# Expert stage of a hybrid encoder kernel: 1024-column chunks, 512-column products, and a job's end inside the next job

## The chip, the cores and the metric

The kernel runs on one core of one Trainium2 chip. The metric is the device time of one execution in microseconds, lower is better. TensorE (PE) multiplies, VectorE (DVE) and ScalarE (ACT) do the elementwise work, and SyncE (SP) issues the transfers from HBM.

## The reference, cut to what matters

Two layers: a mixer of gated linear attention, then a feed-forward part, then a gated per-layer embedding. Layer 0 has a dense SwiGLU; layer 1 has eight experts of which each token takes two. There are 256 tokens of width 1024, and an expert's inner width is 3584. All numbers are float32.

```python
def swiglu(v, wg, wu, wd):
    return (jax.nn.silu(v @ wg) * (v @ wu)) @ wd

def moe_swiglu(v, w_router, wg, wu, wd):
    ...
    top_w, top_i = lax.top_k(probs, TOP_K)
    top_w = top_w / jnp.sum(top_w, axis=-1, keepdims=True)
    gates = jnp.sum(jax.nn.one_hot(top_i, N_EXPERTS, dtype=jnp.float32) * top_w[..., None], axis=-2)
    y = jnp.zeros(v.shape, jnp.float32)
    for e in range(N_EXPERTS):
        y = y + gates[..., e:e + 1] * swiglu(v, wg[e], wu[e], wd[e]).astype(jnp.float32)
    return y.astype(v.dtype)
```

## The kernel before

**Split products.** Each float32 factor is split into a high part, rounded to the matmul type fp32r, and a low part, which is the remainder. `three` makes three products of such pairs: high x high, high x low, low x high (lines 483 to 485). Weights come in units of 1 MB (128 partitions x 2048 numbers). SyncE loads unit n into `ring`, which has 6 slots, once unit n - 6 has been split (`load`, L383). ScalarE rounds it into the high half of `W`, which has 3 slots, once PE is done with unit n - 3 (`high`, L819); VectorE writes the low half (`low`, L1159) and counts `split_ready`, on which PE waits.

**A job** is one expert with up to 128 of its tokens. There are eight, in a loop on each engine. The tokens' rows are gathered by products with a 0/1 matrix `PICK` (`gather`, L690) and rounded into `VH` (ScalarE, L992) and `VL` (VectorE, L1510), transposed: 8 blocks of 128 inner rows x 128 tokens. They are the stationary factor. The inner width is worked through in 14 steps of 256 columns (`FG`). A step has three units: gate and up, whose 8 blocks of 256 columns go through 24 products of 256 columns each, and down, 2 blocks x 2 halves x 3 = 12 products of 512 columns. In HBM a row of a gate or up unit is 256 numbers, 1 KB; a row of a down unit is 1024 numbers, 4 KB.

**Within a step** PE makes gate f, turns step f - 1 (two transposes, L720), makes up f, then down f - 1. ScalarE takes the silu of gate into `SG` (L1003), VectorE multiplies by up into `HS` (L1525). After the turn ScalarE rounds into `HH` (L1009) and VectorE makes the remainder `HL` (L1529). Gate and up use banks 4 to 7 in two halves, the turns banks 2 and 3, and the output banks 0 and 1.

**The end of a job** runs in one piece: last turn, last down, the gather of the next job, then the output is split into `YH` and `YL` (L1042, L1559), scattered to the 256 tokens by products with `PICKT` into banks 4 to 7 (L763, L764), and VectorE adds it to the residual `h`, times the gate (L1567). The next job's first product writes bank 4 and waits for the first of these adds.

Each engine runs its own program in order, so the order of the work is the order of the code; the semaphores only hold it back. After the stage the per-layer embedding follows (`ple`): PE multiplies `PH`, then the norm of `h` is turned (L507).

Of the kernel before, what the change touches and what calls it, by code (L numbers as in the profile page):

```python
# [6 lines left out]
F32 = mybir.dt.float32  # L7
# [20 lines left out]
FG = 256  # L28
RING = 6
# [117 lines left out]
def trunk_kernel(nc, x, p, w_in, gla_wg2, gla_bg, hg_lb_logits, gla_onorm, hg_onorm, w_out, norm_mix,  # L147
# [3 lines left out]
    with ctx:  # L151
# [140 lines left out]
        e_gate = sem("exp_gate_full")  # L292
        e_up = sem("exp_up_full")
        e_silu = sem("exp_silu")
        e_hid = sem("exp_hidden")
        e_ht_full = sem("exp_hiddenT_full")
        e_hh = sem("exp_hiddenT_high")
        e_ht = sem("exp_hiddenT")
        e_down = sem("exp_down_done")
# [8 lines left out]
        NG = FF_EXPERT // FG  # L308
        assert ND % 2 == 1 and NG % 2 == 0 and (3 * NG) % RING == 0
# [23 lines left out]
        def rows(s):  # L333

            return [W[:, s, i, :].rearrange("p (k n) -> p k n", k=2) for i in range(2)]

# [25 lines left out]
        def _(sp):  # L362
# [53 lines left out]
            def job_loads(e, j):  # L416
                def gate(f, n, i):
                    load(UE + n, gate_v[:, bass.ds(e, 1), :, bass.ds(f * FG, FG)].rearrange("p e k f -> p (e k) f"),
                         3 * NG * j + RING * i)

                def up(f, n, i):
                    load(UE + n, up_v[:, bass.ds(e, 1), :, bass.ds(f * FG, FG)].rearrange("p e k f -> p (e k) f"),
                         3 * NG * j + RING * i)

                def down(f, n, i):
                    load(UE + n, down_v[:, bass.ds(e, 1), bass.ds(f, 1), :, :].rearrange("p e g k n -> p (e g k) n"),
                         3 * NG * j + RING * i)

                gate(0, 0, 0)
                up(0, 1, 0)  # L430
                with sp.Fori(0, NG // 2 - 1) as i:
                    for c in range(2):
                        f = 2 * i + 1 + c
                        gate(f, 2 + 3 * c, i)
                        up(f, 3 + 3 * c, i)
                        down(f - 1, 4 + 3 * c, i)
                gate(NG - 1, 3 * NG - 4, 0)
                up(NG - 1, 3 * NG - 3, 0)
                down(NG - 2, 3 * NG - 2, 0)
                down(NG - 1, 3 * NG - 1, 0)  # L440

            job_loads(0, 0)
            sp.wait_ge(table_ready, 1)
            nj = NE + nc.sync.value_load(JT[0:1, 15:16], min_val=0, max_val=NJMAX - NE)
            with sp.Fori(1, nj) as j:
                job_loads(nc.sync.value_load(JT[0:1, bass.ds(j, 1)], min_val=0, max_val=NE - 1), j)
            for n, u in enumerate(TAIL):
                load(UE + n, source(u), 3 * NG * nj)
# [24 lines left out]
        def _(pe):  # L473
# [222 lines left out]
            def job(j):  # L696
                base = NG * j
                further = 3 * NG * j
# [5 lines left out]
                def gate_or_up(f, half, which, n, on, wait, gathering=False):  # L704
                    if wait:
                        pe.wait_ge((e_silu, e_hid)[which], base + f - 1)
                    w = cols(split(n, on))
# [5 lines left out]
                    last.then_inc((e_gate, e_up)[which], 1)  # L713

                def turn(f, half, wait):
                    pe.wait_ge(e_hid, base + f + 1)
                    if wait:
                        pe.wait_ge(e_ht, base + f - 1)
                    for k in range(2):
                        last = nc.tensor.transpose(psum[2 + half][:, k * P:(k + 1) * P],  # L720
                                                   HS[:, half, k * P:(k + 1) * P], ident)
                    last.then_inc(e_ht_full, 1)

                def down(f, half, n, on, first=False, final=False):
                    pe.wait_ge(e_ht, base + f + 1)
                    w = rows(split(n, on))
                    for k in range(2):
                        for c in range(2):
                            last = three(psum[c][:, :], parts((HH, HL), ALL, half, slice(k * P, (k + 1) * P)),
                                         parts(w, ALL, k, slice(c * 512, (c + 1) * 512)),  # L730
                                         first and k == 0, final and k == 1)
                    last.then_inc(e_down, 1)

                def step(f, half, n, on, wait, turn_wait=True, first=False):

                    gate_or_up(f, half, 0, n, on, wait)
                    turn(f - 1, 1 - half, turn_wait)
                    gate_or_up(f, half, 1, n + 1, on, wait)
                    down(f - 1, 1 - half, n + 2, on, first)

                pe.wait_ge(scat_done, 4 * j + 1)
                gate_or_up(0, 0, 0, UE, further, False, gathering=True)
                pe.wait_ge(scat_done, 4 * j + 2)
                gate_or_up(0, 0, 1, UE + 1, further, False)
                pe.wait_ge(scat_done, 4 * j + 4)
                pe.wait_ge(pickT_ready, j + 1)
                step(1, 1, UE + 2, further, False, turn_wait=False, first=True)
                step(2, 0, UE + 5, further, True, turn_wait=False)
                with pe.Fori(1, NG // 2 - 1) as i:
                    step(2 * i + 1, 1, UE + 2, further + RING * i, True)  # L750
                    step(2 * i + 2, 0, UE + 5, further + RING * i, True)
                gate_or_up(NG - 1, 1, 0, UE + 3 * NG - 4, further, True)
                turn(NG - 2, 0, True)
                gate_or_up(NG - 1, 1, 1, UE + 3 * NG - 3, further, True)
                down(NG - 2, 0, UE + 3 * NG - 2, further)
                turn(NG - 1, 1, True)
                down(NG - 1, 1, UE + 3 * NG - 1, further, final=True)
                gather(j + 1)
                pe.wait_ge(ys_ready, j + 1)
                for t in range(NT):  # L760
                    for c in range(2):
                        bank, place = psum[4 + 2 * t + c][:, :], PICKT[:, t * P:(t + 1) * P]
                        mm(bank, place, YH[:, c * 512:(c + 1) * 512], start=True, stop=False)  # L763
                        mm(bank, place, YL[:, c * 512:(c + 1) * 512], start=False, stop=True).then_inc(scat_full, 1)  # L764

            def ple(L, base, further, jobs=0):
                first = 0 if L else 4
                if L:
                    pe.wait_ge(gathered, 2 * jobs + 2)
# [880 lines left out]
```

## Time and profile before

| | us |
|---|---|
| median of 3 runs | 1813.82 |
| runs from, to | 1813.68, 1814.48 |
| the profiled execution's span | 1813.0 |
| PE busy | 1710.6 |
| VectorE busy | 1368.3 |
| ScalarE busy | 1106.4 |
| a job, between two equal products | 130.14 |

The span is 0.8 us below the median of the runs. The profile has the start and length of each instruction, what an idle engine waited for, the TensorE clock that was granted, and the packets of the transfers. Ends of products are modelled: a product of 256 columns is shown 0.28 us long while the next starts after 0.12. The pace is therefore read from starts.

### The profile page before, as it was taken

How to read it: one execution, taken by the hardware profiler on the slowest of the kernel's cores; microseconds unless marked ns; L12 is line 12 of the kernel's file. 1: busy time of each engine (PE TensorE's matmuls, PEld its weight loads, DVE VectorE, ACT ScalarE, POOL GpSimd, SP SyncE). 2: the span in 40 equal slices, each digit the busy share in tenths (PEclk: the TensorE clock that was granted, in tenths of full speed). 3: DMA queues.
4: the chain of work that ended last, by engine and by line, in shares of the span. 5: the costliest groups of instructions: out<-in, count | busy, mean ns of one | idle time of the engine just before them, and what ended most of it. 6: DMA issues, size and time to landing. Idle time of an engine off the chain costs nothing.

```text
span 1813.0 us, 31453 instructions
## 1 busy us (share of the span) xinstructions
PE 1710.6 (94%) x12137; PEld 1617.3 (89%) x12137; DVE 1368.3 (75%) x1403; ACT 1106.4 (61%) x1210; POOL 126.5 (7%) x160
## 2 busy tenths in 40 slices
PE   7989799999998977999999999999999999999997
PEld 7978789998898867998998998998998998999997
DVE  5587844545458796788888888888888888888884
ACT  5543443345545244777777777777777777777764
POOL 0036300000002640000000000000000000000000
PEclk9986999999999598999999999999999999999999
DMA  9620245555453013799998998998998998998980
GB/s 324 200 67 1 89 144 187 185 185 162 125 181 114 1 36 128 259 364 328 329 363 302 353 361 300 357 361 296 360 361 297 361 360 300 358 361 297 362 306 24
DMA packets 344746, 446.32 MB, mean 246 GB/s; under 512 B 8044, under 2 KB 311800, under 8 KB 344696
## 3 DMA queue, kind: packets, MB, share of 16 engines
q1 hardware_dynamic: 344696, 445.61, 73.1%
q8 instruction: 36, 0.59, 0.1%
q14 instruction: 14, 0.11, 0.0%
HBM read 444.54 MB, written 1.05 MB: 246 GB/s over the span
## 4 chain that ended last, share of the span: by engine, by line
PE 62%; DVE 4%; ACT 1%; issue 1%; DVEq 0%; ACTq 0%
PE bank L483 19%; PE bank L484 18%; PE bank L485 18%; PE bank L690 2%; PE bank L720 1%; PE bank L572 1%; PE bank L585 1%; PE bank L507 1%; DVE X L1237 0%; DVE X L1341 0%; DVE VL L1510 0%; DVE X L1250 0%; DVE h L1567 0%; ACT VH L992 0%; DVE X L1260 0%
## 5 line engine op out<-in xcount | busy, mean ns | idle before, releaser
L1159 DVE TENSOR_TENSOR W<-ring,W 128x2048 fp32r<-128x2048 f32 x421 | 963.1, 2290 | 311.9 <-ACT W L819 311.3
L819 ACT ACTIVATE W<-ring 128x2048 fp32r<-128x2048 f32 x421 | 806.6, 1917 | 257.2 <-PE bank L485 254.1
L483 PE MATMUL bank<-W,VH 128*128 128x256 f32 x1792 | 516.4, 288 | 7.0 <-DVE h L1567 7.0
L485 PE MATMUL bank<-W,VL 128*128 128x256 f32 x1792 | 507.6, 283 | 0.0
L484 PE MATMUL bank<-W,VH 128*128 128x256 f32 x1792 | 507.4, 283 | 0.0
L483 PEld LDWEIGHTS bank<-W,VH 128*128 128x128 f32 x1792 | 343.5, 192 | 12.4 <-issue 8.6
L484 PEld LDWEIGHTS bank<-W,VH 128*128 128x128 f32 x1792 | 344.1, 192 | 3.7
L485 PEld LDWEIGHTS bank<-W,VL 128*128 128x128 f32 x1792 | 343.5, 192 | 0.0
L483 PE MATMUL bank<-W,HH 128*128 128x512 f32 x536 | 210.9, 393 | 8.1 <-DVE HL L1529 8.1
L484 PE MATMUL bank<-W,HH 128*128 128x512 f32 x536 | 210.0, 392 | 0.0
L485 PE MATMUL bank<-W,HL 128*128 128x512 f32 x536 | 208.6, 389 | 0.0
L483 PE MATMUL bank<-XH,W 128*128 128x256 f32 x624 | 176.6, 283 | 0.0
L484 PE MATMUL bank<-XL,W 128*128 128x256 f32 x624 | 176.6, 283 | 0.0
L485 PE MATMUL bank<-XH,W 128*128 128x256 f32 x624 | 176.6, 283 | 0.0
L483 PE MATMUL bank<-W,XH 128*128 128x256 f32 x512 | 147.4, 288 | 9.5 <-DVE XL L1190 9.5
L484 PE MATMUL bank<-W,XH 128*128 128x256 f32 x512 | 146.3, 286 | 0.0
L485 PE MATMUL bank<-W,XL 128*128 128x256 f32 x512 | 146.2, 285 | 0.0
L483 PEld LDWEIGHTS bank<-W,HH 128*128 128x128 f32 x536 | 101.1, 189 | 27.7 <-issue 9.9
L483 PEld LDWEIGHTS bank<-XH,W 128*128 128x128 f32 x624 | 119.8, 192 | 0.8 <-issue 0.4
L485 PEld LDWEIGHTS bank<-W,HL 128*128 128x128 f32 x536 | 100.7, 188 | 21.9
L484 PEld LDWEIGHTS bank<-XL,W 128*128 128x128 f32 x624 | 119.8, 192 | 0.4
L485 PEld LDWEIGHTS bank<-XH,W 128*128 128x128 f32 x624 | 119.8, 192 | 0.0
(234 smaller groups left out, 2011.4 us busy)
## 6 DMA issues: line engine op xcount, KB each, us to landing
ring<-in_w_exp_gate_dram SPq DMA_DIRECT2D x112, 1024.0 KB, 5.1
ring<-in_w_exp_up_dram SPq DMA_DIRECT2D x112, 1024.0 KB, 5.8
ring<-in_w_exp_down_dram SPq DMA_DIRECT2D x112, 1024.0 KB, 5.4
ring<-in_w_in_dram SPq DMA_DIRECT2D x34, 1024.0 KB, 5.8
ring<-in_w_dense_gate_dram SPq DMA_DIRECT2D x11, 1024.0 KB, 5.3
ring<-in_w_dense_up_dram SPq DMA_DIRECT2D x11, 1024.0 KB, 5.3
ring<-in_w_dense_down_dram SPq DMA_DIRECT2D x11, 1024.0 KB, 5.0
ring<-in_w_out_dram SPq DMA_DIRECT2D x8, 1024.0 KB, 5.4
```

Of the source, the lines that this page charges most:

```text
L483: mm(out, left[0], right[0], start=start, stop=False, skip_group_check=True)
L484: mm(out, left[0], right[1], start=False, stop=False, skip_group_check=True)
L485: return mm(out, left[1], right[0], start=False, stop=stop, skip_group_check=True)
L507: last = mm(psum[first_bank + b][:, kk * T + t * P:kk * T + (t + 1) * P], h[:, t, k * P:(k + 1) * P], SCALE[:, t, :], start=True, stop=True)
L572: last = mm(psum[4 + n % 4][:, c * P:(c + 1) * P], k_ap, q_ap, start=True, stop=True)
L585: last = mm(o, masked_scores(L, n)[:, c * P:(c + 1) * P], V[:, s, head * P:(head + 1) * P], start=(part == 0 and c == 0), stop=(part == 1 ...
L690: last = mm(psum[2 + k // 4][:, (k % 4) * P:(k % 4 + 1) * P], part[:, t, k * P:(k + 1) * P], PICK[:, t, :], start=(t == 0 and part is NH), ...
L720: last = nc.tensor.transpose(psum[2 + half][:, k * P:(k + 1) * P], HS[:, half, k * P:(k + 1) * P], ident)
L819: fn(W[:, n % SPLIT_RING, 0, :], ring[:, n % RING, :], ACT.Copy).then_inc(high_ready, 1)
L1159: tt(W[:, s, 1, :], ring[:, n % RING, :], W[:, s, 0, :].bitcast(F32), ALU.subtract).then_inc(split_ready, 1)
```

## The change

- **Chunks.** The inner width is cut into three chunks of 1024 columns and one of 512 (`WIDE`, `CHUNKS`). A gate or up unit of a wide chunk holds 2 blocks x 1024 columns (4 KB rows), of the narrow one 4 blocks x 512 (2 KB rows). There are still 42 units a job.
- **Products.** Each gate or up product has 512 columns. Gate uses banks 4 and 5, up banks 6 and 7; `SG`, `HS`, `HH` and `HL` are used at their full 2 x 512 columns.
- **Order.** PE: gate c, turn c - 1 (8 transposes, 4 for the last chunk), up c, down c - 1 (4 units, 2 for the last chunk).
- **A job's end.** Its last chunk's turn and down, the split of y, the scatter and the adds stand inside the next job; the scatter is in two halves over banks 2 and 3. Job 0 stands ahead of the loop without these parts, and what is left of the last job comes after it (`last_job_end`, `last_scatter`). The gather for the next job stands ahead of the last down of a job, and `PICK` is transposed in the middle of it.
- **Waits.** One semaphore `used_up` counts the units that PE has used; ScalarE waits on it for each unit.

```diff
+WIDE = 1024
+CHUNKS = FF_EXPERT // WIDE
+PER_JOB = 42
...
+        def place_in_job(i, first):
+            return i if first and i < 8 else i - 2
...
+                wide(gate_v, 0, 0)
+                wide(up_v, 0, 4)
+                if not first:
+                    down(before, 12, 8, 2)
+                wide(gate_v, 1, 10)
+                wide(up_v, 1, 14)
+                down(e, 0, 18, 4)
+                wide(gate_v, 2, 22)
+                wide(up_v, 2, 26)
+                down(e, 4, 30, 4)
+                narrow(gate_v, 34)
+                narrow(up_v, 36)
+                down(e, 8, 38, 4)
...
-                    for k in range(KD):
-                        if gathering and k == KD // 2:
-                            pe.wait_ge(gathered, 2 * j + 2)
-                        last = three(psum[4 + 2 * half + which][:, 0:FG], parts((VH, VL), ALL, k), parts(w, ALL, k),
-                                     k == 0, k == KD - 1)
+                            for half in range(2 if c < CHUNKS else 1):
+                                last = three(psum[banks + half][:, :], parts((VH, VL), ALL, k),
+                                             parts(w, ALL, kk, slice(half * 512, (half + 1) * 512)),
+                                             k == 0, k == KD - 1)
+                        last.then_inc(used_up, 1)
...
                 pe.wait_ge(gathered, 2 * j + 1)
+                gate_or_up(0, 0, 0, gathering=True)
+                if not first:
+                    turn(CHUNKS, 4 * j)
+                gate_or_up(1, 0, 4)
+                if not first:
+                    down([place(8), place(9)], 4 * j, further, CHUNKS)
+                gate_or_up(0, 1, 10)
+                turn(0, 4 * j + 1)
+                gate_or_up(1, 1, 14)
+                pe.wait_ge(e_ht, 4 * j + 1)
+                if not first:
+                    pe.wait_ge(pickT_ready, j)
+                    pe.wait_ge(ys_ready, j)
+                    scatter(0, (2, 3))
+                down_of(0, 18)
+                if not first:
+                    pe.wait_ge(scat_done, 4 * j + 2)
+                    scatter(1, (2, 3))
+                gate_or_up(0, 2, 22)
+                if not first:
+                    pe.wait_ge(scat_done, 4 * j + 4)
+                turn(1, 4 * j + 2)
+                gate_or_up(1, 2, 26)
...
+                down_of(1, 30)
+                gate_or_up(0, 3, 34)
                 pe.wait_ge(pickT_ready, j + 1)
+                turn(2, 4 * j + 3)
+                gate_or_up(1, 3, 36)
+                pe.wait_ge(e_ht, 4 * j + 3)
                 gather(j + 1)
+                down_of(2, 38)
...
+                def split_high(i):
+                    if first and i in (8, 9):
+                        return
+                    n = place_in_job(i, first)
+                    act.wait_ge(used_up, further + n - 2)
                     high(UE + n, turns)
...
+                for i in (35, 36, 37, 38):
+                    split_low(i)
+                dve.wait_ge(e_hh, 7 * j + 6)
+                turned_low(0)
+                turned_low(1).then_inc(e_ht, 1)
+                split_low(39)
+                split_low(40)
                 gather_low(j + 1)
...
+            def last_job_end(nj):
+                pe.wait_ge(gathered, 2 * nj + 2)
+                turn(CHUNKS, 4 * nj)
+                down([-2, -1], 4 * nj, PER_JOB * nj, CHUNKS)
+
+            def last_scatter(nj):
+                pe.wait_ge(pickT_ready, nj)
+                pe.wait_ge(ys_ready, nj)
+                scatter(0, (2, 3))
+                scatter(1, (0, 1))
```

PE at the end of a job, before: the scatter (its eight products), and the jump back. The names are output bank, then the two factors.

```order
L763 MATMUL bank4<-YH,PICKT 128x512 [waits exp_y_split]
L764 MATMUL bank4<-YL,PICKT 128x512
L763 MATMUL bank5<-YH,PICKT 128x512
L764 MATMUL bank5<-YL,PICKT 128x512
L763 MATMUL bank6<-YH,PICKT 128x512
L764 MATMUL bank6<-YL,PICKT 128x512
L763 MATMUL bank7<-YH,PICKT 128x512
L764 MATMUL bank7<-YL,PICKT 128x512
L794 ISA
L794 COMPARE_AND_BRANCH
```

PE in the changed kernel, inside the next job: the end of the last up unit of chunk 1, the first half of the scatter, and the first down unit of chunk 0.

```order
L501 MATMUL bank7<-W,VL 128x512
L735 MATMUL bank2<-YH,PICKT 128x512 [waits exp_y_split,pickT_ready,exp_hiddenT]
L736 MATMUL bank2<-YL,PICKT 128x512
L735 MATMUL bank3<-YH,PICKT 128x512
L736 MATMUL bank3<-YL,PICKT 128x512
L494 REGISTER_ALU [waits exp_hiddenT]
L499 MATMUL bank0<-W,HH 128x512 [waits split_ready]
L500 MATMUL bank0<-W,HH 128x512
```

The scatter moved from the end of the job to between units 17 and 18 of the next, and its second half (the same rows, waiting on the adds of the first) to between units 21 and 22.

VectorE at the end of a job, before: the adds to `h` stand together, behind the remainders of the gathered rows and ahead of one remainder of weights.

```order
L1510 SCALAR_TENSOR_TENSOR VL<-bank3,RC,VH 128x128 x3
L1565 REGISTER_ALU [waits gate_ready]
L1567 SCALAR_TENSOR_TENSOR h<-bank4,GATE,h 128x512 [waits scatter_full]
L1567 SCALAR_TENSOR_TENSOR h<-bank5,GATE,h 128x512 [waits scatter_full]
L1565 REGISTER_ALU
L1567 SCALAR_TENSOR_TENSOR h<-bank6,GATE,h 128x512 [waits scatter_full]
L1567 SCALAR_TENSOR_TENSOR h<-bank7,GATE,h 128x512 [waits scatter_full]
L1157 REGISTER_ALU
L1159 TENSOR_TENSOR W<-ring,W 128x2048 [waits high_ready]
```

VectorE in the changed kernel, in the stretch of units 20 to 23: one wide instruction between each two remainders of weights.

```order
L1243 TENSOR_TENSOR W<-ring,W 128x2048 [waits high_ready]
L1607 REGISTER_ALU
L1609 SCALAR_TENSOR_TENSOR h<-bank2,GATE,h 128x512 [waits scatter_full]
L1241 REGISTER_ALU
L1243 TENSOR_TENSOR W<-ring,W 128x2048 [waits high_ready]
L1607 REGISTER_ALU
L1609 SCALAR_TENSOR_TENSOR h<-bank3,GATE,h 128x512 [waits scatter_full]
L1241 REGISTER_ALU
L1243 TENSOR_TENSOR W<-ring,W 128x2048 [waits high_ready]
L1656 REGISTER_ALU
L1657 REGISTER_ALU [waits exp_silu]
L1620 TENSOR_TENSOR HS<-bank6,SG 128x512 [waits exp_unit_used]
```

The adds moved into the stream of weight remainders, one per unit.

## Rows read from the trace of the kernel before

**Rows 1.** The page, part 1: busy time, share, instructions of each engine.

```profile
PE 1710.6 (94%) x12137; PEld 1617.3 (89%) x12137; DVE 1368.3 (75%) x1403; ACT 1106.4 (61%) x1210; POOL 126.5 (7%) x160
```

**Rows 2.** Windows: length, PE, PEld, DVE, ACT, POOL busy (instructions), clock, DMA share, GB/s.

```profile
715.00:1800.00 1085.00, 1065.12 (x7565) 1002.13 (x7565) 912.13 (x791) 772.12 (x699) 0.00 (x0) 0.99 0.94 321
858.44:988.58 130.14, 128.13 (x911) 120.33 (x911) 111.11 (x89) 94.43 (x84) 0.00 (x0) 1.00 0.99 338
```

**Rows 3.** Waits, 860 to 1760 us (seven job ends): total us, times, longest.

```profile
PE bank L483 <- DVE HL L1529: 7.1, 7, 1.0
PE bank L483 <- DVE h L1567: 6.0, 6, 1.0
```

**Rows 4.** Chain of waits at one job's end: start us, us, what.

```profile
977.94 0.39 ACT HH L1009
978.36 0.44 DVE HL L1529
...
981.92 3.54 PE bank L690 x32
...
987.79 0.67 DVE h L1567
```

**Rows 5.** Timeline of PE inside a job: start us, length, instruction.

```profile
1000.39 0.40 PE L483 MATMUL bank<-W,HH 128*128 128x512 f32 x1
...
1003.14 0.28 PE L483 MATMUL bank<-W,VH 128*128 128x256 f32 x1
...
1005.89 0.28 PE L485 MATMUL bank<-W,VL 128*128 128x256 f32 x1
...
1006.35 0.28 PE L484 MATMUL bank<-W,VH 128*128 128x256 f32 x1
```

**Rows 6.** Timeline at the end of the last job.

```profile
1762.40 0.39 PE L485 MATMUL bank<-W,HL 128*128 128x512 f32 x1
...
1762.83 1.09 ACT L1042 ACTIVATE YH<-bank 128x512 fp32r<-128x512 f32 x2 [1.83 <-PE bank L485]
...
1768.57 2.72 DVE L1567 SCALAR_TENSOR_TENSOR h<-bank,GATE,h 128x512 f32<-128x512 f32 x4
```

**Rows 7.** Groups by shape in one job, 858.44 to 988.58: busy us, mean ns.

```profile
L1159 DVE TENSOR_TENSOR W<-ring,W 128x2048 fp32r<-128x2048 f32 x42 | 96.1, 2290 | 16.6 <-ACT W L819 16.5
L819 ACT ACTIVATE W<-ring 128x2048 fp32r<-128x2048 f32 x42 | 80.6, 1919 | 18.4 <-PE bank L485 18.4
...
L992 ACT ACTIVATE VH<-bank,RC 128x128 fp32r<-128x128 f32 x8 | 2.3, 369 | 1.3 <-PE bank L690 1.3
...
L1003 ACT ACT_TABLE_LOAD x1 | 1.3, 1283 | 0.0
L1559 DVE TENSOR_TENSOR YL<-bank,YH 128x512 fp32r<-128x512 f32 x2 | 1.3, 680 | 0.0
```

**Rows 8.** Transfers: packets at 886 to 888, at 898 to 900, and an issue.

```profile
DMA packets 681, 0.70 MB, mean 349 GB/s; under 512 B 0, under 2 KB 681, under 8 KB 681
q1 hardware_dynamic: 681, 0.70, 110.3%
...
DMA packets 217, 0.74 MB, mean 371 GB/s; under 512 B 14, under 2 KB 43, under 8 KB 217
q1 hardware_dynamic: 217, 0.74, 101.2%
...
ring<-in_w_exp_up_dram SPq DMA_DIRECT2D x112, 1024.0 KB, 5.8
```

**Rows 9.** A wait of PE before a norm is turned, and the window behind it.

```profile
700.29 4.95 PE L507 MATMUL bank<-SCALE,h 128*128 128x128 f32 x29 [3.08 <-DVE SCALE L1169]
...
700.00:705.00 5.00, 4.71 (x29) 4.71 (x30) 3.62 (x6) 3.28 (x6) 0.00 (x0) 0.66 0.07 23
```

**Rows 10.** Timeline: the first product of job 0 and of job 1.

```profile
726.47 0.56 PE L483 MATMUL bank<-W,VH 128*128 128x256 f32 x1
...
858.44 0.38 PE L483 MATMUL bank<-W,VH 128*128 128x256 f32 x1 [1.00 <-DVE h L1567]
```

**Rows 11.** DMA queues between 1120 and 1760 us (one line), and the instruction queue in the whole span.

```profile
q1 hardware_dynamic: 162354, 217.34, 99.3%
...
q8 instruction: 36, 0.59, 0.1%
```

More of the change, by code:

```diff
@@ L414, in _ @@
             down_v = w_exp_down[0].rearrange("e (g k p) n -> p e g k n", p=P, k=2)
[L416 to L440, printed above, removed]
@@ L442, in _, with job_loads, wide, narrow @@
-            job_loads(0, 0)
+            def job_loads(e, before, j, first=False):
+                def wide(view, c, i):
+                    for u in range(4):
+                        load(UE + place_in_job(i + u, first),
+                             view[:, bass.ds(e, 1), 2 * u:2 * u + 2, c * WIDE:(c + 1) * WIDE]
+                             .rearrange("p e k f -> p (e k) f"), PER_JOB * j)
+                def narrow(view, i):
+                    for u in range(2):
+                        load(UE + place_in_job(i + u, first),
+                             view[:, bass.ds(e, 1), 4 * u:4 * u + 4, CHUNKS * WIDE:FF_EXPERT]
+                             .rearrange("p e k f -> p (e k) f"), PER_JOB * j)
+                def down(of, g, i, count):
+                    for u in range(count):
+                        load(UE + place_in_job(i + u, first),
+                             down_v[:, bass.ds(of, 1), g + u, :, :].rearrange("p e k n -> p (e k) n"), PER_JOB * j)
+                wide(gate_v, 0, 0)
[11 more added lines that the diff above has]
+                down(e, 8, 38, 4)
@@ L443, in _ @@
+            expert = lambda j: nc.sync.value_load(JT[0:1, bass.ds(j, 1)], min_val=0, max_val=NE - 1)
+            job_loads(0, None, 0, first=True)
             sp.wait_ge(table_ready, 1)
@@ L694, in gather, with turn @@
                         last.then_inc(gather_full, 1)
-            def job(j):
-                base = NG * j
-                further = 3 * NG * j
-                pe.wait_ge(gathered, 2 * j + 1)
+            def turn(c, ready):
+                pe.wait_ge(e_hid, ready)
+                for m in range(8 if c < CHUNKS else 4):
+                    last = nc.tensor.transpose(psum[2 + m // 4][:, (m % 4) * P:(m % 4 + 1) * P],
+                                               HS[:, m // 4, (m % 4) * P:(m % 4 + 1) * P], ident)
+                last.then_inc(e_turned, 1)
@@ new lines, in down @@
+            def down(units, ready, further, c, first_of_job=False):
+                pe.wait_ge(e_ht, ready)
+                for u, n in enumerate(units):
+                    w = rows(split(UE + n, further))
+                    for k in range(2):
+                        m = 2 * u + k
+                        for half in range(2):
+                            last = three(psum[half][:, :], parts((HH, HL), ALL, m // 4, slice((m % 4) * P, (m % 4 + 1) * P)),
+                                         parts(w, ALL, k, slice(half * 512, (half + 1) * 512)),
+                                         first_of_job and m == 0, c == CHUNKS and m == 3)
+                    last.then_inc(used_up, 1)
@@ L715, in turn @@
[L715 to L744, printed above, removed]
@@ L793, in _ @@
                     nj = NE + nc.tensor.value_load(JT[0:1, 15:16], min_val=0, max_val=NJMAX - NE)
-                    with pe.Fori(0, nj) as j:
+                    job(0, first=True)
+                    with pe.Fori(1, nj) as j:
                         job(j)
-                    ple(1, UE, 3 * NG * nj, nj)
+                    ple(1, UE, PER_JOB * nj, nj)
         def both_ways(t, offset, m, step):
```

342 lines of the change are left out of this document (214 added, 128 removed).

## The prediction, made blind

> **What bounds the kernel now.** I read the page's busy shares first: TensorE (PE) is busy for 94% of the span [rows 1]. Then the stages: from 715 to 1800 us the eight expert jobs run, 60% of the span, with PE busy for 1065 of 1085 us; every other engine has room [rows 2]. One job is the stretch between two starts of the same product, 130.14 us. The list of waits then says that PE almost never waits inside a job: about 1.0 us for `HL` and 1.0 us for the adds to `h`, once per job each [rows 3]; the chain at a job's end shows both in place [rows 4]. So the reader is to see a job paced by products, with one seam of 2 us. What a change is worth here is how much product time and how much seam it takes, and whether the weight pipeline (load, ScalarE's rounding, VectorE's remainder) can feed the faster pace.
>
> **Pace of a product.** Starts of products of 512 columns run from 1000.39 to 1003.14, twelve in 2.75 us: 0.2292 each. The next 24, of 256 columns, start from 1003.14 to 1005.89, 23 steps: 0.1196 each, 2.87 us for a unit of weights [rows 5]. Two of 256 columns take 10.0 ns more than one of 512. Check on the whole job: 28 gate and up units x 2.87 = 80.36; 14 down units x 2.75 = 38.50; 14 turns (two transposes each), about 0.22 each by the gap between 1005.89 and 1006.35 less two steps, = 3.08; the two transposes of `PICK` 0.22; gather 3.54 [rows 4]; scatter 8 x 0.229 = 1.83; the two waits 2.0. Together 129.5; 0.6 remains unexplained and I keep it.
>
> The Trainium skill (TensorE: Matmul & The Clock Gate, Back-to-back issue gap) gives an isolated spacing of columns over 2.4 GHz plus 2.5 ns; by it halving the count would save 336 x 2.5 ns = 0.8 us a job where the rows give 3.4, and the result would be about 20 us later. The measured spacing decides.
>
> **Part 1: gate and up products of 512 columns.** Per job 672 products become 336: 336 x 10.0 ns = 3.36 us off PE's path. All 42 units now cost 2.75: 115.50. The form (stationary 128 x 128, 512 fp32r columns moving) is that of the down product, so its pace is read, not guessed.
>
> **Part 2: turns in groups.** 28 transposes a job as before, in groups of 8, 8, 8 and 4 instead of 14 pairs. Each pair delays the product behind it; a transpose alone may cost half of a pair's 0.22 (3.08 a job), at the least about 0.07 (2.0). I take 2.7, nearer to the row.
>
> **Part 3: the seam.** The last chunk's turn, down, rounding of y, scatter and adds move into the next job. The work stays (gather 3.54, scatter 1.83, `PICK` 0.22) but the 2.0 us of waits should go, if other products cover them. The wait for `HL` becomes: hidden rows ready, four units of up products (11 us) before the down. The adds follow a scatter and PE runs four down units (11 us) before it needs the bank. The gather's eight roundings on ScalarE, 2.3 us [rows 7], and as much on VectorE lie beside four down units. All covered. A steady job is then 115.50 + 2.7 + 0.22 + 3.54 + 1.83 + 0.6 = **124.4 us**, 5.7 less.
>
> **Does the weight pipeline follow?** ScalarE may round unit m once PE is done with m-3. The hand-off PE to ScalarE is 0.20 (the last product's slot ends at 1762.63, ScalarE starts at 1762.83 [rows 6]); then 1.92, 0.1, 2.29 on VectorE, 0.1 to PE [rows 7]: 4.6 us against two units of PE, 5.5. Slack 0.9. Into that go the wide instructions: one of 512 columns occupies VectorE 0.6 to 0.7 (adds: four in 2.72 [rows 6]; `YL` 0.68 long [rows 7]) and the code puts at most one between two roundings, save two after unit 38, where PE makes a turn and the gather follows. VectorE needs 2.2 + 0.6 = 2.8 to 2.9 per unit against 2.75, so six units in a row with an insert fall behind by 0.1 each; the two half scatters, 0.9 us each on PE, fall into the same stretch and give it back. ScalarE: 1.92 + 0.55 = 2.5. VectorE's whole job is about 109 us of 124 (42 x 2.2 = 92 and some 17 of the rest). I price it at nothing, upper bound under rival A.
>
> **Loads.** 28 units a job change from 1 KB to 4 KB rows (four of them to 2 KB). Between 886 and 888 us only 1 KB packets move: 681 in 110.3% of 32 engine-us, 52 ns each, at 349 GB/s. At 898 to 900 mostly 4 KB packets: 32.4 engine-us less 43 x 0.052 leave 30.2 for 174, 174 ns each, so a third more bytes per engine time [rows 8]. The faster job needs 42 units = 44.04 MB in 124.4 us = 354 GB/s, and 381 inside a run of products. At the old packets' 349 the loads would be the limit; at 4 KB (256 packets are 2.8 us of 16 engines at 100%, 2.5 at the 110% that the rows reach) they are not, and a load has about 14 us from a free slot to its use against 5.8 us to land [rows 8]. Bounds: strided 4 KB rows cost something between the two rows; even if 28 cost 3.0 us and 14 cost 2.8, a job's loads are 123.2 us, under 124.4. Hidden at either end: zero, and DMA's share falls from 0.99.
>
> **The end of the stage.** After the last job one turn, two down units and the scatter have nothing behind which to hide. Rounding of unit 44 starts 0.2 after PE's last product, 1.92, then `HH` 0.6; VectorE is in its remainder until 4.4, then `HL` 0.6, hand-off 0.14: PE's down starts 5.2 us after, with 4.5 idle. Then 5.5 us of down. Idle of 3.08 us before 700.29 was followed by a granted clock of 0.66 in the next 5 us, 3.4 of them at 1.2 GHz [rows 9]: I add 1.8. Then `YH`, `YL`, PE's ple products 2.9, scatter, four adds 2.7: the last add ends 6.3 us after the down. From there to the end the code is as before; PE is idle for 2.6 us instead of 0.4 before the last norm's products, so half the price of a slow stretch, 0.8.
>
> **Sum.** The first product of job 0 starts at 726.47 [rows 10]; job 0 took 131.97 until 858.44, 1.83 over a steady one (it begins at 1.2 GHz). After: 124.4 + 1.83 - 5.5 - 0.33 - 1.83 (no down, turn, scatter of a job before) = 118.6. Seven more: 870.8. That is 1715.9. Down from 1721.1, with the clock 1728.4, last add 1734.7 against 1768.57 + 2.72 = 1771.29 [rows 6]: 36.6 earlier, less 0.8 = 35.8. Span 1813.0 - 35.8 = 1777.2. The runs' median is 0.8 above the span: **1778.0 us**.
>
> **Rivals.** *A: the weight pipeline slips.* Where ScalarE and VectorE both have an insert on the same unit's way, the way is 4.6 + 0.5 + 0.6 = 5.7, over 5.5. It holds if idle time on the two is not where it is needed. For: slack is only 0.9, and ScalarE already waits for PE for each unit, VectorE for ScalarE. Against: inserts on ScalarE fall ahead of the release, not after it, and a job's two table loads on ScalarE (1.28 each [rows 7]) leave the loop. At 0.2 us x 10 places x 8 jobs it costs 16: 1794; at 0.4, 1810 is its end.
>
> *B: PE's code comes late at the jump back (ends slower).* The job's body on PE grows from about 870 to 1200 instructions, counting a weight load with each product, that is from 3.4 to 4.7 blocks of 16 KB. If the first block must be fetched again at each jump, PE stands still until it lands; the price is between 0 and the 5.8 us that a load takes under this traffic. Seven jumps x 5.8 = 41, more than the 35.8: 1819. It decides from 5.1 us a jump. Against: between 1120 and 1760 us the queue list has the data queue alone and no instruction packet, while PE jumped back over 3.4 blocks [rows 11]; 36 packets in all are the code once.
> The Trainium skill (Runtime: NRT & Kernel Launch, Instruction fetch mechanics) says that a taken branch outside a window of two blocks forces such a fetch; the trace shows none at 3.4 blocks, so the rule as stated does not hold here.
>
> *C: the waits go, the pace does not change* (the new products keep 2.87 per unit, since their weights change banks each three products): 3.4 x 8 back, 1805. Against: down products do just that at 2.75.
>
> **Chances.** Forecast 0.68 (1771 to 1787: transposes 0 to 6 less, the leftover 5 less, clock 2.6 less or 3 more, small waits); A 0.15; C 0.03; B 0.06; still faster than 1770, 0.03; something unseen 0.05, half of it slower. The range runs from 1770 to 1799. About 0.2% is what a measurement of this kernel can tell from no change: faster 0.89, same 0.03, slower 0.08.
>
> **What would show it.** Steady job 124.4 between equal products; starts 0.229 apart in gate and up; no PE wait on `HL`, `h` or `W` inside a job, one of about 4.5 us after the last; DMA share nearer 0.9 with mostly 4 KB packets; ScalarE's table loads gone from the jobs. Wrong if PE waits on line 1243's `W` in each job (A), if instruction packets appear in the stage with PE idle on issue (B), or if gate products start 0.239 apart (C).

## The result, and the profile after

| | before | after |
|---|---|---|
| median of 4 runs, us | 1814.15 | 1769.95 |
| runs from, to | 1813.68, 1816.38 | 1768.6, 1771.72 |
| span of the profiled execution | 1813.0 | 1769.2 |
| a steady job | 130.14 | 123.17 |

The ratio is 0.9752, with a 95% interval from 0.9738 to 0.9766. The change takes 44.2 us off where 35.8 were forecast: right in sign and in kind, and 8 us too small. The result lies 0.05 us below the low end of the range.

The page of the changed kernel, part 1 (as [rows 1]) and, of its part 3, the two queues of [rows 11]:

```profile
PE 1674.7 (95%) x9449; PEld 1479.3 (84%) x9449; DVE 1360.8 (77%) x1291; ACT 1078.9 (61%) x1083; POOL 126.3 (7%) x160
...
q1 hardware_dynamic: 180856, 445.61, 70.7%
q8 instruction: 42, 0.69, 0.2%
```

PE has 2688 products fewer, 336 in each of eight jobs, and is still the engine that sets the time. The windows answer to [rows 2]: the stage from the first job to its last product, and one job.

```profile
715.00:1707.00 992.00, 988.72 (x4595) 825.32 (x4596) 878.53 (x648) 722.59 (x539) 0.00 (x0) 0.99 0.95 350
834.28:957.46 123.18, 123.18 (x576) 102.76 (x575) 110.12 (x75) 90.79 (x67) 0.00 (x0) 1.00 0.97 358
```

In one job PE is busy for all of 123.18 us. The seam is gone, and the list of waits between 860 and 1715 us (as [rows 3]) says so as well:

```profile
ACT W L866 <- PE bank L501: 219.3, 290, 1.7
DVE W L1243 <- ACT W L866: 87.4, 179, 1.4
PEld bank L499 <- DVE W L1243: 4.8, 1, 4.8
PE bank L499 <- DVE HL L1599: 4.6, 1, 4.6
```

PE waits once, for `HL`, and its weight load waits in the same place, behind the last job. ScalarE waits for PE 290 times and VectorE for ScalarE 179 times: the weight pipeline is driven by PE and never holds it up.

The chain of waits (as [rows 4]): a turn and the gather in job 1, the small turn in job 2 (jobs are counted from 0), and the first products behind the gather of job 7 (start, length):

```profile
947.59 0.87 PE bank L716 x8
953.93 3.52 PE bank L706 x32
979.33 0.44 PE bank L716 x4
...
1692.97 3.52 PE bank L706 x32
1696.49 0.29 PE bank L499
...
1699.10 0.23 PE bank L501
...
1705.22 0.23 PE bank L501
```

From the gather at 953.93 to that at 1692.97 are six jobs, 739.04 us: 123.17 each. The groups of eight transposes are new, 0.87 us. The last lines hold the step that failed. The ten products between 1696.78 and 1699.10 are 0.232 apart, the 27 up to 1705.22 are 0.2267. ScalarE's roundings in job 0, one a unit, show the second pace in an independent way (timeline of ScalarE):

```profile
734.50 1.92 ACT L866 ACTIVATE W<-ring 128x2048 fp32r<-128x2048 f32 x1 [0.85 <-PE bank L501]
737.22 1.92 ACT L866 ACTIVATE W<-ring 128x2048 fp32r<-128x2048 f32 x1 [0.80 <-PE bank L501]
739.94 1.92 ACT L866 ACTIVATE W<-ring 128x2048 fp32r<-128x2048 f32 x1 [0.80 <-PE bank L501]
742.66 1.92 ACT L866 ACTIVATE W<-ring 128x2048 fp32r<-128x2048 f32 x1 [0.80 <-PE bank L501]
744.60 1.28 ACT L1060 ACT_TABLE_LOAD   x1
```

A unit takes 2.72 us, 12 x 0.2267, where the forecast took 2.75 from [rows 5]. Those twelve products stood directly behind products of another form. The last line is a table load that stays in job 0.

The end of the stage, chain of waits (as [rows 6]) and then two windows, the second of them around the last norm's products:

```profile
1707.26 0.25 PE bank L501
1707.53 1.92 ACT W L866
...
1711.68 0.70 DVE HL L1599
...
1712.50 0.79 PE bank L499
1713.28 0.43 PE bank L500
...
1717.55 0.43 PE bank L501
1717.98 0.32 PE bank L499
...
1726.42 0.75 DVE h L1609
```

```profile
1712.00:1718.00 6.00, 5.50 (x13) 4.34 (x14) 0.36 (x1) 0.00 (x0) 0.00 (x0) 0.50 0.05 18
1730.00:1737.00 7.00, 5.96 (x38) 5.96 (x39) 5.07 (x10) 5.04 (x11) 0.00 (x0) 0.76 0.00 0
```

The down units start 5.0 us after the last product, and the granted clock is 0.50, the lower of its two levels, for the next 5.5 us. Eleven products are 0.43 apart, and the two units take 8.3 us (1712.50 to 1720.8) in place of 5.5.

### The profile page after: what moved, and what is told of

It is laid out like the page before. It is cut to its first block, busy times and chain, and to the rows that moved or that the text cites. A ratio compares the mean times of both kernels' runs of the same rounds, so it can differ in the third digit from the quotient of the medians.

```text
span 1769.2 us, 24821 instructions
## 1 busy us (share of the span) xinstructions
PE 1674.7 (95%) x9449; PEld 1479.3 (84%) x9449; DVE 1360.8 (77%) x1291; ACT 1078.9 (61%) x1083; POOL 126.3 (7%) x160
## 4 chain that ended last, share of the span: by engine, by line
PE 61%; DVE 4%; ACT 1%; issue 1%; DVEq 0%; ACTq 0%
PE bank L499 18%; PE bank L501 18%; PE bank L500 18%; PE bank L706 2%; PE bank L716 1%; PE bank L601 1%; PE bank L588 1%; PE bank L523 1%; DVE X L1321 1%; DVE X L1425 1%; DVE X L1334 0%; ACT W L866 0%; PE bank L735 0%; PE bank L736 0%; DVE X L1344 0%
## 5 line engine op out<-in xcount | busy, mean ns | idle before, releaser
L499 PE MATMUL bank<-W,VH 128*128 128x512 f32 x896 | 352.8, 394 | 0.5 <-DVE W L1243 0.5
L501 PE MATMUL bank<-W,VL 128*128 128x512 f32 x896 | 350.1, 391 | 0.0
L500 PE MATMUL bank<-W,VH 128*128 128x512 f32 x896 | 349.7, 390 | 0.0
L501 PEld LDWEIGHTS bank<-W,VL 128*128 128x128 f32 x896 | 168.8, 188 | 35.6
L499 PEld LDWEIGHTS bank<-W,VH 128*128 128x128 f32 x896 | 169.0, 189 | 35.2 <-issue 0.9
L500 PEld LDWEIGHTS bank<-W,VH 128*128 128x128 f32 x896 | 169.0, 189 | 34.2
```

The costliest lines, as they stand in the source:

```text
L499: mm(out, left[0], right[0], start=start, stop=False, skip_group_check=True)
L500: mm(out, left[0], right[1], start=False, stop=False, skip_group_check=True)
L501: return mm(out, left[1], right[0], start=False, stop=stop, skip_group_check=True)
```

## The experiments

Each set of kernels had runs of the kernel before beside it on the same chip (1815.25, 1814.33, 1814.21 and 1815.66 us). All diffs are against the changed kernel, and the changed kernel itself ran twice more as a control, in the second set and the third:

> The changed kernel itself, as the partner of the three others on this chip: 1770 within 3 us, jobs 123.17 us apart.

> The changed kernel itself once more, as the partner of the run above: 1770 within 2 us.

It gave 1770.05 us (ratio 0.9753 [0.9737, 0.9769]) and 1769.66 (0.9750 [0.9737, 0.9764]), with steady jobs of 123.13 and 123.17.

**The rows of the loads (e1).** Gate and up units of the wide chunks hold 8 blocks of 256 columns again, 1 KB rows. A unit then holds other weights than its products take it for; what is multiplied changes, not how much.

```diff
-                             view[:, bass.ds(e, 1), 2 * u:2 * u + 2, c * WIDE:(c + 1) * WIDE]
+                             view[:, bass.ds(e, 1), :, c * WIDE + u * FG:c * WIDE + (u + 1) * FG]
```

> The changed kernel, but each wide gate and up unit is fetched as 8 blocks of 256 columns in 1 KB rows (24 of 42 units a job); the weights then lie elsewhere in the slot than the products assume, so the expert output is other numbers at the same work. Theory (PE sets the pace, the row length is hidden): a job stays at 123.2 us and the run within 2 us of the changed kernel's 1770, since 24 units at 3.0 us, 4 at about 2.8 and 14 at 2.6 are 120 us of loads. Rival (the 4 KB rows are what makes the job faster): the loads' 3.0 us replaces PE's 2.72 in the runs of gate and up units, ScalarE waits on the ring, and a job takes 125 us or more: 1785 or later.

1769.54 us, ratio 0.9746 [0.9729, 0.9762], the same as the changed kernel, with jobs of 123.17. Its window of one job:

```profile
834.00:957.00 123.00, 123.00 (x575) 102.57 (x575) 109.95 (x75) 90.81 (x67) 0.00 (x0) 1.00 1.04 357
```

The queue's share rises from 0.97 to 1.04 and PE stays busy throughout. The 4 KB rows give nothing to the time. The 357 GB/s are a mean over units of all three row lengths. In a stretch with 1 KB packets alone the queue moves 349, as the forecast read in [rows 8], where the changed kernel moves 380 in the same stretch:

```profile
1103.00:1125.00 22.00, 22.00 (x99) 18.22 (x98) 20.12 (x12) 17.55 (x13) 0.00 (x0) 1.00 1.10 349
```

PE does not wait here either. By these rates the loads fall behind by about 0.7 MB in the 22 us, an estimate; the ring holds six units of 1 MB, and between 860 and 1700 us SyncE still waits for a free slot ahead of 286 loads (287 in the changed kernel), so the loads keep their lead. The rate of 1 KB rows was read rightly; that it would be the limit was not.

**Half the columns again (e2), and for up alone (e9).** Each product of 512 columns is written as two of 256; everything else stays. In e9 only those of up are, `range(1 + which)`. The two halves of a bank are begun one after the other, which changes what is summed; the work is the same in number and form.

```diff
+                                for q in range(2):
+                                    last = three(psum[banks + half][:, q * FG:(q + 1) * FG], parts((VH, VL), ALL, k),
+                                                 parts(w, ALL, kk, slice(half * 512 + q * FG, half * 512 + (q + 1) * FG)),
+                                                 k == 0, k == KD - 1)
```

> The changed kernel with each 512-column product of gate and up made as two of 256 columns. Theory (the pace of long runs of wide products is 0.2267, which the forecast took as 0.2292): 336 pairs a job at 2 x 0.1196 instead of 0.2267, 12.5 ns each, 4.2 us a job, 33.6 in all: 1803. Rival (the forecast's 10.0 ns was right and the 8 us come from elsewhere): 27 us more, 1797. Second rival (narrow products ran at 0.1196 only because of the work around them): starts are not 0.12 apart.

> The changed kernel with only the up products made as two of 256 columns. The job's body on PE is then 1537 instructions, 6.0 blocks of 16 KB, between the changed kernel's 4.7 (no instruction packet between 1000 and 1700 us) and 7.3 of the run with both split (52 packets there, jobs of 130.4 after a first of 127.4). Pace theory: 168 pairs x 12.5 ns = 2.1 us a job, 125.3. Code theory: if a body of 6.0 blocks still stays in, no packets and 1787; if it does not, 2 to 3 us more per jump, 1800 to 1807. I expect the first, less surely, as the fetch also runs a block or two ahead.

e2 took 1821.49 us, ratio 1.0033 [1.0022, 1.0045]: 0.3% slower than the kernel before, and 18 us more than expected. Its jobs tell two things apart. The first in the loop took 127.44, which is 123.17 + 4.27: 336 x 12.7 ns. All later ones took 130.2 to 130.6. So the pace is worth 4.27 a job, 34 us in eight, and something else costs 3 us from the second loop job on. The transfers between 1200 and 1700 us, where the changed kernel has no instruction packet (it has none between 1000 and 1700), and PE's waits there:

```profile
q1 hardware_dynamic: 47500, 168.71, 93.4%
q8 instruction: 38, 0.62, 0.5%
```

```profile
PEld bank L499 <- DVE W L1244: 6.5, 3, 2.3
PE bank L499 <- issue: 5.3, 5, 1.2
PE bank L499 <- DVE W L1244: 5.2, 3, 1.9
PEld bank L500 <- issue: 4.4, 4, 1.3
```

e9 took 1787.37 us, ratio 0.9849 [0.9832, 0.9865]. Every steady job took 125.24, 2.07 more: 168 x 12.3 ns, the pace alone. It has 44 instruction packets in all, and none between 1000 and 1700 us. Counted by the order of instructions, a weight load with each product, the loop's body on PE has 1201 instructions in the changed kernel, 1537 in e9 and 1873 in e2. A packet is 16 KB (0.62 MB in 38 above); with 256 instructions in each, a figure cited below, these are an estimated 4.7, 6.0 and 7.3 blocks. Rival B of the forecast, late code, was wrong for the change and seems to be right for e2. But e2 also changes the products, so the length had to be tried alone.

**The length of the code alone (e11, e12).** PE gets waits that have long been met, in the loop's jobs alone: five ahead of the first product of each triple (e11), and as many again ahead of the second (e12, shown).

```diff
+                if padding[0]:
+                    for s_, n_ in ((x_in, 16), (small_in, 16 * NSMALL), (p_in, 16 * DEPTH), (masks_in, 16), (wg2_in, 32 * DEPTH)):
+                        pe.wait_ge(s_, n_)
                 mm(out, left[0], right[0], start=start, stop=False, skip_group_check=True)
+                if padding[0]:
+                    for s_, n_ in ((x_in, 16), (small_in, 16 * NSMALL), (p_in, 16 * DEPTH), (masks_in, 16), (wg2_in, 32 * DEPTH)):
+                        pe.wait_ge(s_, n_)
                 mm(out, left[0], right[1], start=False, stop=False, skip_group_check=True)
```

> The changed kernel with five waits on long-satisfied semaphores ahead of each triple of products in the job loop's body on PE (jobs 1 to 7), the products untouched. It separates code size from product form. Theory (a body too long to stay in is fetched again at each jump back): instruction packets appear in all jobs, job 0 to 1 is unchanged, and from the second jump on a job is 2.5 to 3 us longer, about 1788, with PE idle on issue near the start of a job. Rival (what made the jobs of the run with 256-column products 130.4 instead of 127.4 was the product form): jobs stay at 123.2 with no idle on issue, or all of them, the first too, are longer by the time of the waits.

> The loop's body on PE gets five waits that have long been met, ahead of the first and of the second product of each triple. e11, with five ahead of the first alone, executed 27,467 instructions against 24,822, 378 more in each of the seven loop jobs, and lost nothing; its body is then about 1201 + 378 = 1579 instructions, 6.2 blocks of 16 KB. This kernel should execute some 2 x 378 more a job, about 1957 or 7.6 blocks, against 1873 or 7.3 in e2 (all gate and up products in pairs of 256 columns), whose later jobs took 130.4 us where its first loop job took 127.4. Theory code: the body no longer stays on the engine, so instruction packets appear after 1200 us as in e2, PE stands idle on issue once or twice a job, and the jobs take 3 us more from the second on, about 126.2 us: 1770 + 6 x 3 = 1788, with over 100 instruction packets. Rival product form: what e2 lost beyond its pace comes from its products of 256 columns and not from the length of the code; then this one keeps 123.2 us a job and 1770 us with about 46 packets. Rival cost of the waits themselves: each met wait takes PE's sequencer some time, so the spacing of products rises from the first loop job on, with no packets; 0.01 us more a product would be 5 us a job and 1805.

e11: 1768.31 us, ratio 0.9746 [0.9728, 0.9764], jobs of 123.17, 43 instruction packets, none between 1000 and 1700 us. Against its expectation nothing was lost; but it executed only 2646 instructions more, 378 a loop job, where 840 waits had been written. Its body has 6.2 blocks, no more than e9, so that run did not reach the case.

e12: 1805.79 us, ratio 0.9949 [0.9933, 0.9966], with the changed kernel's own products, where 1788 was expected. It executed 714 instructions more a job, a body of 7.5 blocks. Its first loop job took 123.17, as before; the next ones 128.62, 129.82, 129.81, 130.07, 129.58 and 129.60. The transfers between 1200 and 1700 us, and the timeline of PE at a jump back:

```profile
q1 hardware_dynamic: 46942, 169.15, 91.6%
q8 instruction: 34, 0.56, 0.4%
```

```profile
1093.95 0.39 PE L509 MATMUL bank<-W,HL 128*128 128x512 f32 x1
1097.97 0.76 PE L504 MATMUL bank<-W,VH 128*128 128x512 f32 x1 [3.63 <-issue]
1098.53 0.63 PE L508 MATMUL bank<-W,VH 128*128 128x512 f32 x1
1098.96 0.63 PE L509 MATMUL bank<-W,VL 128*128 128x512 f32 x1
```

The first product of the new job comes 4.0 us after the one before it, with 3.63 idle on issue, and the next ones are 0.43 apart. The window behind it shows a granted clock of 0.51 for six microseconds, with 15 products:

```profile
1098.00:1104.00 6.00, 6.00 (x15) 4.72 (x16) 0.60 (x1) 0.44 (x1) 0.00 (x0) 0.51 0.86 335
```

Some 34 packets in 3.9 jobs are nine a job, so the body is fetched anew each time and not one block of it. Rival B as the forecast priced it (between 0 and 5.8 us a jump, deciding from 5.1) is right in kind, 6.5 us a job with the clock included, but only for a body of 7.5 blocks; at 4.7 to 6.2 there is nothing. The loss begins at the jump from job 1 to job 2: the loop has seven jobs and so six jumps back, where the forecast counted seven. The two rivals named beside it fall: the form of e2's products isn't needed for the loss, and the extra waits leave the first loop job at 123.17, so they cost nothing themselves. e2 lost only 3 a job, in two gaps behind each of its six jumps (PE idle for 1.2 to 1.9 us, then for 0.7 to 1.2), and its clock did not fall there. The list above puts three of the first gaps down to `W`; they come only with the jumps, and the run does not settle how much of them is the fetch.

The Trainium skill (Runtime: NRT & Kernel Launch, Instruction fetch mechanics) gives PE's store as 128 KB, which is eight blocks of 16 KB with 256 instructions each, and also says that a taken branch outside a window of two blocks forces a fetch. The runs show no fetch by the rule of two blocks: a loop of up to 6.2 blocks stayed. One of 7.3 did not, though that is less than eight; where between them the line lies wasn't tried.

**The order at the seam (e3, e4).** e3 puts the gather back behind the last down unit of a job; e4 turns the last chunk directly ahead of its down, and not four units of up products ahead. The diffs show PE; in both, the roundings and remainders on ScalarE and VectorE move with the products, in e3 behind those of unit 44.

```diff
-                gather(j + 1)
                 down_of(2, 38)
+                gather(j + 1)
```

```diff
-                if not first:
-                    turn(CHUNKS, 4 * j)
                 gate_or_up(1, 0, 4)
                 if not first:
+                    turn(CHUNKS, 4 * j)
                     down([place(8), place(9)], 4 * j, further, CHUNKS)
```

> The changed kernel with the gather of the next job moved back behind the last down units, and its roundings and remainders behind the three roundings that follow. Theory (the four down units are the cover that hides the gather's 2.3 us on ScalarE and VectorE): PE waits for VH and VL at each job's start. From the first half's end 0.2 + 1.14 + 1.13 less the second half's 1.76 are 0.7 us, and up to 2 us where ScalarE is still rounding unit 44: 7 to 16 us over the changed kernel, 1777 to 1786. Rival (the place of the gather does not matter): within 2 us.

> The changed kernel with the turn of a job's last chunk moved from ahead of the four up units to directly ahead of the down that needs it, and the rounding and remainder with it (behind unit 9). Theory (the up units are the cover of the HL wait): PE idles between turn and down for 0.2 + ScalarE 0.6 + VectorE behind the remainder of unit 9: about 2.0 us a job, seven jobs, 14 us: 1784. Rival (the wait is small because the down would wait for W anyway): under 0.5 us a job, 1773 or less.

e3: 1797.77 us, ratio 0.9899 [0.9883, 0.9916], 28 us more than the changed kernel, where 7 to 16 were expected. Its list of waits from 860 to 1720 us and the window behind one of the gaps:

```profile
PEld bank L499 <- issue: 12.9, 6, 2.2
PE bank L499 <- DVE VL L1594: 12.1, 6, 2.0
```

```profile
973.50:976.50 3.00, 2.94 (x7) 2.37 (x8) 0.86 (x4) 0.00 (x0) 0.00 (x0) 0.51 1.01 389
```

Each gap is 2.0 us. With the one at 844 us, ahead of the list, there are seven, 14.1 us in all. The clock falls at each of them, and its jobs are 3.5 to 5.1 us longer than 123.17: the lower clock takes most of the other 14.

e4: 1789.52 us, ratio 0.9859 [0.9843, 0.9876]; 1784 was expected. PE waits for `HL` seven times:

```profile
PE bank L499 <- DVE HL L1599: 12.9, 7, 1.9
```

Four of its jobs took 125.23 to 125.26, 2.07 more than 123.17: the gap and its hand-off. Three took 126.84 to 126.87, behind a gap of the same length: another 1.6 for the clock that fell. So the turn ahead of four units of up products is worth 19 us, two for each seam and more where the clock goes.

**The slack of the weight pipeline (e8).** VectorE adds two constant tiles of 512 columns sixteen times a job, 9.6 us, one in each second or third unit; the sum goes to a tile that nobody reads.

```diff
+                def extra(p):
+                    if not (first and p == 0):
+                        dve.wait_ge(extra_done, 16 * j + p)
+                    tt(EXTRA[:, :], CST[:, 0:512], CST[:, 512:1024], ALU.add).then_inc(extra_done, 1)
```

> The changed kernel with an idle extra addition of 512 columns on VectorE behind each of the 16 wide instructions that stand between the weight remainders of a job (HL, HS, YL; not the adds to h). Theory (the weight pipeline has 0.9 us of slack per unit and falls behind by 2.2 + 0.6 + 0.6 - 2.72 = 0.7 per unit with a doubled insert): two such units in a row pass the slack, so PE waits some 0.5 us at each of 6 pairs, 3 us a job: 1790 to 1800. If the slack is larger than 0.9: under 1775. Rival A of the forecast (the slack is used up as it is): 16 x 0.6 on the path, 10 us a job, 1840 or more.

1781.81 us, ratio 0.9819 [0.9802, 0.9835]: 12 us more, where 20 to 30 were expected. A job took 1.2 more for 9.6 of work. VectorE's waits for ScalarE fall from 87.4 to 38.1 us, and PE's weight loads wait for `W` 28 times, 10.8 us in all. So the slack (0.9 by the forecast) takes single inserts, and starts to give where they stand close. Rival A had the right mechanism, but needs far more work than the change puts in.

**The end of the stage (e6, e10).** e6 puts three of the four groups of ple products ahead of the last down, the scatter behind the fourth, and gives ScalarE its silu table early. e10 leaves them and moves the split of one unit of ple weights (unit 44 of a job, which is unit 2 of the next) from a job's end to the next job's start, so that at the end of the stage `HH` and `HL` come first.

```diff
-                    last_job_end(jobs)
+                    last_turn(jobs)
...
-                    if L and n == 2:
-                        last_scatter(jobs)
+                    if L and n == 3:
+                        down([-2, -1], 4 * jobs, PER_JOB * jobs, CHUNKS)
...
+                if L:
+                    last_scatter(jobs)
...
+                    fn(WARM[:, 1:2], WARM[:, 0:1], ACT.Silu)
```

```diff
-                for i in (3, 4, 5, 6, 7):
+                for i in (3, 4, 5, 6, 7) if first else (2, 3, 4, 5, 6, 7):
...
-                for i in (41, 42, 43, 44):
+                for i in (41, 42, 43):
```

> A version that is meant to beat both: the changed kernel with three of the four per-layer-embedding products (the proj, 1.44 us each) moved between the last turn and the last down, the scatter behind the fourth, and ScalarE's silu table loaded by a dummy silu behind the first gather. Theory (PE's 4.5 us gap after the last job and the 1.2 GHz stretch behind it are what the stage's end costs): the gap shrinks to about 0.5, the down's 24 products go back from 7.9 to 5.4 us, last add 3 to 5 us earlier; the table load's stall in job 0 (0.5 us of PE) goes: 1765 to 1767. Rival (the end is bound by the split of y, scatter and adds, which now have less beside them, so that PE idles there and the clock falls ahead of the norm instead): within 1 us of the changed kernel.

> A version that is meant to beat both: the changed kernel with the rounding and the remainder of unit 44 moved from the end of each job's code to the start of the next (the same order inside the loop), so that behind the last job HH and HL come ahead of them. Theory: HL is ready 0.44 + 0.2 + 0.6 + about 1.2 = 2.5 us after PE's last product instead of 5.0, the idle gap is 2.0 us instead of 4.1; jobs stay at 123.17. 2.5 us earlier if the clock still falls behind the gap, up to 5 if it does not: 1765 to 1768. Rival (the end waits for something else, as in the run with the embedding's products moved): 1770.

e6: 1774.2 us, ratio 0.9773 [0.9754, 0.9792], no gain and some 4 us lost. The timeline says why:

```profile
1711.40 0.58 PE L499 MATMUL bank<-W,PH 128*128 128x256 f32 x1 [3.89 <-DVE W L1245]
```

The ple products wait for the split of unit 44, which stands ahead of `HL` on VectorE, so the gap is 3.9 us still and the down behind them ends later. The table load is worth little: from the first gather to the second are 110.81 us, against 110.92 to 111.35 in eight runs that keep it, with the products of job 0 as they are. PE still waits for `W` in job 0, 0.33 us at 753.5 instead of 0.47 at 750.8.

e10: 1766.00 us (1765.81 to 1767.58), ratio 0.9735 [0.9722, 0.9748], as expected, against 1769.66 for the changed kernel beside it. It is faster than both kernels. The first down product, and the chain behind it:

```profile
1709.79 0.49 PE L499 MATMUL bank<-W,HH 128*128 128x512 f32 x1 [1.85 <-DVE HL L1600]
```

```profile
1711.21 0.30 PE bank L501
1711.51 0.43 PE bank L499
...
1714.50 0.35 PE bank L500
```

The gap is 1.85 us instead of 4.57. The clock still falls, but later, and seven products are 0.43 apart, not eleven: 2.7 + 4 x 0.2 = 3.5 of the 3.7.

## Why the prediction was wrong in its size

**Pace of a product: the step that failed.** It put 0.2292 on all 504 products of 512 columns of a job, the mean of twelve that stood between products of 256 columns [rows 5]. In long runs they are 0.2267 apart: 504 x 0.0025 = 1.3 us a job. e2 and e9 show it from the other side: 12.7 and 12.3 ns for two halves against one whole, where the forecast took 10.0. The term was given no range.

The kernel before showed the pace already, since the mean takes in a slow start. Of the eleven steps between those twelve starts, the first five take 1.17 us (0.234 each) and the other six 0.2267 each; a run of 48 such products in the dense part of layer 0 has 24 steps of 0.2267 as well (timelines of PE before):

```profile
1001.56 0.39 PE L485 MATMUL bank<-W,HL 128*128 128x512 f32 x1
...
1002.92 0.39 PE L485 MATMUL bank<-W,HL 128*128 128x512 f32 x1
```

```profile
426.34 0.39 PE L485 MATMUL bank<-W,HL 128*128 128x512 f32 x1
...
431.78 0.39 PE L485 MATMUL bank<-W,HL 128*128 128x512 f32 x1
```

**A steady job** is then 504 x 0.2267 = 114.3, turns 3 x 0.87 + 0.44 = 3.05 (forecast 2.7), `PICK` 0.22, gather 3.52, scatter 8 x 0.2267 = 1.81: 122.9, and 0.3 is left over of 123.17, of which the slow starts of the runs are a part (ten steps of 0.232 behind the last gather are 0.05). The forecast had 124.4 with 0.6 left over. Pace -1.25 and leftover -0.3, turns +0.35: together the 1.2 that a job was overestimated, seven times 8.6.

**Job 0** began at 726.27 (forecast 726.47) and job 1 at 845.2 (845.1). That this came out right is partly luck. The pace and the leftover made the job 1.5 shorter than forecast, but the granted clock stayed at 0.50 until 731.6 (730.7 in the kernel before), and PE waited 0.47 for `W` at 750.8. The claim that both table loads leave the jobs holds in the loop alone. The load at 744.60 stands ahead of that wait; by e6 the wait is 0.33 without it, so the load itself cost little.

**The seam** held: no wait for `HL`, `h` or `VL` in a job, and e3 and e4 show what each cover is worth.

**Weight pipeline and loads** priced at nothing: right, but the load's share of 0.97 missed "nearer 0.9". By share and rate, the queue moves 369 GB/s at full share against 341 before, 8% more. The forecast's "a third more" does not follow from its own figures: 1 KB in 52 ns and 4 KB in 174 ns are a fifth more bytes per engine time, and a third of the units had 4 KB rows before.

**The end of the stage.** The wait was 4.6 (forecast 4.5), the last add 6.35 after the down (6.3). The clock's price was 2.8 and not 1.8: [rows 9] followed a gap of 3.08, this one is 4.57. From the last add to the end 42.0 (42.5). In the sum of the span: steady jobs -8.6, the end of job 0 +0.2, the wait ahead of the down -0.1, the down +1.0, the end -0.5, and together with the forecast's 1777.2 that is 1769.2.

**Rivals.** A and C did not happen, nor B, though e12 shows its mechanism for a longer body. With six jumps B's highest price is 35 us and not 41, and it decides from 6.0 us a jump. The forecast kept 0.03 for a time under 1770.

## What to carry to other kernels

Read the pace of an instruction from a run as long as the one you mean to make, or from the end of a short one, past its slow start, and give it a range: 1% of it was here worth more than all other errors together. Where a loop's body on PE grows, count its instructions against what has been seen to stay, since here a loop that stayed cost nothing and one that didn't cost 3 to 6.5 us a turn. Put a dependent step (a turn, a gather) four units ahead of its use, and count a gap of 2 us as up to two and a half times its length (e3), since the clock may fall behind it.

## What the runs showed of the chip that was not expected

- Behind the gather's transposed products the first ten products of 512 columns are 0.232 apart, then 0.2267; behind products of 256 columns it is the first five steps that are slow, 0.234. A product of 256 columns among its like takes 0.1196.
- The same gap of 1.85 us cost 2.07 us in four jobs of e4 and 3.67 in three: whether the clock falls is not settled by the gap's length alone. In e3 it fell at all seven gaps of 2.02, in e2 at none of twelve between 0.7 and 1.9. What settles it stays open.
- A loop body of 6.2 blocks of 16 KB on PE is jumped back over without an instruction packet; with 7.3 and 7.5 about nine or ten packets a job appear.
- Loads in 1 KB rows alone ran at 349 GB/s and a share of 1.10 for 22 us, where those in 4 KB rows ran at 380 and 1.00, with no cost in time.
